# First stage of a decoder step: fillers ahead of the input products removed, constants and late loads moved behind the input weights

**Trace summary.** The page is one execution under the profiler, slowest core; times in us unless marked ns, Lnnn a source line. Parts: engine busy times, 40 slices in busy tenths (PEclk is TensorE's granted clock), DMA queues, the critical chain, the costliest instruction groups (busy, mean ns, idle before and its releaser), DMA issues.

```text
span 1333.8 us, 26606 instructions
## 1 busy us (share of the span) xinstructions
PE 1097.1 (82%) x11514; PEld 683.8 (51%) x11514; DVE 505.7 (38%) x1338; ACT 317.0 (24%) x799; POOL 59.3 (4%) x87
## 2 busy tenths in 40 slices
PE   9999989956957758599999999979758659677687
PEld 7776645523524424257876667546324325333356
DVE  4893442211212212226587872713112213122145
ACT  4564221100101100015234651311101101101123
POOL 0120000000000000000200100000000000000000
PEclk9999988977968978799998999989878879878899
DMA  9636499999999999999503558899999999999991
GB/s 334 189 139 277 154 428 426 426 428 426 427 427 427 426 427 426 424 410 328 200 29 144 216 199 347 318 425 427 426 428 425 429 425 428 427 426 425 426 367 39
DMA packets 63647, 464.19 MB, mean 348 GB/s; under 512 B 17908, under 2 KB 29265, under 8 KB 36110
## 3 DMA queue, kind: packets, MB, share of 16 engines
q1 hardware_dynamic: 54382, 338.36, 62.2%
q0 software_dynamic: 8992, 123.74, 22.3%
q10 hardware_dynamic: 144, 0.26, 0.1%
HBM read 460.80 MB, written 2.49 MB: 347 GB/s over the span
## 4 chain that ended last, share of the span: by engine, by line
PE 50%; DMA 39%; DVE 4%; issue 3%; ACT 2%; SPq 2%; DVEq 0%
DMA area<-in_w_exp_up_dram 35%; PE ps L1039 13%; PE ps L1053 5%; PE ps L1362 4%; PE ps L2065 4%; PE ps L2704 3%; PE ps L2284 2%; DMA area<-in_conv_w_in_dram 2%; PE ps L941 2%; PE ps L3003 2%; DMA area<-in_w_exp_down_dram 2%; PE ps L591 2%; PE ps L2946 1%; PE ps L1570 1%; PE ps L2674 1%
## 5 line engine op out<-in xcount | busy, mean ns | idle before, releaser
L1039 PE MATMUL ps<-area,uT 128*32 128x256 f32 x2560 | 174.7, 432 | 95.5 <-DMA area<-in_w_exp_up_dram 91.7
L1039 PE MATMUL ps<-area,xsT 128*32 128x256 f32 x2048 | 147.3, 451 | 87.6 <-DMA area<-in_w_exp_up_dram 85.6
L1889 DVE TENSOR_TENSOR hidden<-silu,ps 128x128 f32<-128x128 f32 x72 | 20.7, 288 | 469.2 <-ACT silu L1739 467.3
L1039 PEld LDWEIGHTS ps<-area,uT 128*32 128x32 f32 x2560 | 88.9, 124 | 178.2 <-DMA area<-in_w_exp_up_dram 101.3
L1053 PE MATMUL ps<-area,hiddenT 128*32 128x256 f32 x2304 | 146.3, 395 | 24.0 <-issue 19.9
L1039 PEld LDWEIGHTS ps<-area,xsT 128*32 128x32 f32 x2048 | 75.5, 129 | 156.7 <-DMA area<-in_w_exp_up_dram 92.7
L1739 ACT ACTIVATE silu<-ps 128x128 f32<-128x128 f32 x72 | 19.9, 277 | 450.6 <-PE ps L1039 450.6
L1794 DVE COPY y<-ps 32x256 f32<-32x256 f32 x140 | 58.2, 416 | 179.9 <-PE ps L1053 177.9
L1053 PEld LDWEIGHTS ps<-area,hiddenT 128*32 128x32 f32 x2304 | 70.3, 112 | 89.9 <-issue 37.6
L1362 PE MATMUL ps<-sel,u_rows 128*128 128x256 f32 (+1 forms) x384 | 109.7, 412 | 1.9 <-ACT xsT L1699 1.9
L1725 ACT COPY y<-ps 32x256 f32<-32x256 f32 x140 | 51.2, 366 | 160.3 <-PE ps L1053 159.5
(11 more groups left out here) (421 smaller groups left out, 1268.2 us busy)
## 6 DMA issues: line engine op xcount, KB each, us to landing
area<-in_w_exp_gate_dram SPq DMA_DIRECT2D x60, 2048.0 KB, 26.0
area<-in_w_exp_up_dram SPq DMA_DIRECT2D x60, 2048.0 KB, 32.5
area<-in_w_exp_down_dram POOLq DMA_DIRECT2D x50, 2048.0 KB, 15.3
area<-in_w_exp_down_dram SPq DMA_DIRECT2D x12, 2048.0 KB, 21.3
area<-in_conv_w_in_dram SPq DMA_DIRECT2D x8, 1024.0 KB, 21.7
area<-in_w_exp_gate_dram SPq DMA_DIRECT2D x8, 1024.0 KB, 14.3
area<-in_w_exp_up_dram SPq DMA_DIRECT2D x8, 1024.0 KB, 16.9
area<-in_w_ple_gate_dram SPq DMA_DIRECT2D x8, 1024.0 KB, 17.5
```

What stands on the lines that cost most here:

```text
L1039: last = pe.matmul(s.ps[SLOT * j:SLOT * (j + 1), bank, 0:2 * P].rearrange("p (a f) -> p a f", a=2), xT[:, k, :], up[:, :, k, j * P:(j + 1) ...
```

**Starting point.**

| | us |
|---|---|
| median of 3 runs | 1337.82 |
| lowest and highest | 1336.83, 1341.6 |
| the profiled execution's own time | 1335.44 |
| its span | 1333.8 |
| TensorE busy in it | 1097.1 (82%) |
| VectorE busy | 505.7 (38%) |
| ScalarE busy | 317.0 (24%) |
| chain that ended last | PE 50%, DMA 39%, DVE 4% |

**Task.**

```python
def conv_module(u, ctx, w_in, b_in, w_dw, b_dw, ln_g, ln_b, w_out, b_out):
    a = u @ w_in + b_in
    z = a[..., :D_MODEL] * jax.nn.sigmoid(a[..., D_MODEL:])
    full = jnp.concatenate([ctx.astype(z.dtype), z], axis=1)
    y = lax.conv_general_dilated(full, w_dw[:, None, :].astype(z.dtype), window_strides=(1,), padding='VALID',
                                 dimension_numbers=('NWC', 'WIO', 'NWC'), feature_group_count=D_MODEL) + b_dw
    n = layernorm(y, ln_g, ln_b)
    out = jax.nn.silu(n) @ w_out + b_out
    return out, full[:, -(CONV_W - 1):]

for i in range(DEPTH):                      # run_group, DEPTH = 2, the first layer has the convolution
    u = rmsnorm(h, g_mix[i])
    out = conv_module(u, ...)               # second layer: latent attention
    h = h + out
    h = h + hier_moe(rmsnorm(h, g_ffn[i]), ...)
    h = ple_add(h, p[i], g_ple[i], ...)
```

**Modification.** The 16 products of ones ahead of the input products go. The constants (all but the first 128 columns, which were loaded before) are issued behind the eighth block of `w_in` instead of behind the fourth. SyncE then waits for the sixth block of `w_in` to be in before it issues the cache rows, the layer inputs and all that follows.

```diff
@@ -494,11 +494,10 @@
             sp.dma_start(tap_rows, io["conv_w_dw"][0]).then_inc(s.taps_in.sem, 16)
-            for k in range(4):
+            for k in range(DC):
                 load_conv_in(sp, s, io, k)
             sp.dma_start(s.const[:, P:NCONST], io["constants"][:, P:NCONST]).then_inc(s.const_in.sem, 16)
-            for k in range(4, DC):
-                load_conv_in(sp, s, io, k)
+            sp.wait_ge(s.win_in[5].sem, s.win_in[5].at(16))
             io_ctx = io["cache_conv"][0].rearrange("b k d -> (b k) d")
             early = [(ctx_rows, io_ctx.rearrange("(i p) d -> p i d", p=120))]
@@ -557,8 +556,6 @@
             pe.wait_ge(s.turned_out_dve.sem, DC // 2 + 1)
             pe.wait_ge(s.turned_out_act.sem, DC // 2 + 1)
-            for k in range(16):
-                pe.matmul(s.ps[:, 7, 0:P], s.ones[:], s.ones[:], start=True, stop=True)
             for k in range(DC):
                 own = (s.raw_act, s.raw_dve)[k % 2]
                 pe.wait_ge(own.sem, own.at(k // 2 + 1))
```

**Predicted.** It took the one DMA queue feeding the input products as the bound. Terms 0.4 + 1.0 + 2.0 - 1.6 gave 1.8 us, of which 1.2 us was kept: 1336.6 us, range 1333.4 to 1339.8 us.

**Effect.** The kernel needs nearly the same time, 0.45% more.

| | before | changed |
|---|---|---|
| median, us | 1339.45 (7 runs) | 1345.74 (7 runs) |
| lowest and highest, us | 1336.83, 1341.95 | 1342.16, 1352.64 |
| ratio of the runs | | 1.0045, interval 1.0026 to 1.0063 |
| span of the profiled execution, us | 1333.8 | 1340.5 |

The changed kernel is slower by about 6.0 us (0.0045 of 1339.45), with 3.5 to 8.4 us as the interval; the two profiled executions differ by 6.7 us.

What follows compares the result with a forecast made beforehand.

Steps and rivals of the forecast that it cites:

- a change of -1.2 us: Whole kernel: the part kept of a summed gain of 1.8 us, since loads may still come last once; 1336.6 us predicted.
- constants in at about 30 us: First stage: VectorE's diagonals, at 27.99 us before the change, wait for the constants until about 30 us.
- The bound on VectorE: First stage: after the constants, 5 us of diagonals and 5 us of norm, done near 40 us, inside the products' end.
- The strongest way to a slower kernel: First stage: half clock holds through several blocks and late constants make VectorE last; some 4 us, or 1341.8 us.
- the 4 us named for both together: First stage: loss if half clock lasts several blocks and VectorE finishes last, giving 1341.8 us.
- The chance of 0.02: Whole kernel: probability given to slower, beside 0.05 for faster by over 0.5% and 0.93 for within 0.5%.
- No fillers: gain of 0.4 us less 1.6 us for the half clock: Before the input products: fillers cover a data wait, removal gains at most 0.4 us; products starting at half clock cost 1.6.
- First weights 1 us sooner: Input DMA queue: without constants and cache rows sharing it, first weights land about 1 us sooner.
- Waits ahead of the sixth and seventh block gone: Input products: TensorE's idle time of 1.77 and 0.19 us before these blocks vanishes, entered as 2.0 us.
- the 1.8 us of the sum: First stage: total gain, 0.4 + 1.0 + 2.0 - 1.6 us, of which 1.2 us was kept.
- Late loads needed only after 51 us: Behind the first stage: the late loads are not needed until after 51 us.
- What the stage gains passes on whole: First stage to kernel end: its gain arrives in full, as expert weights are asked for when its projections end.

**Why the prediction was wrong.**

**The cause of the measured outcome.** The constants, issued behind the last block of weights, landed at 38.8 us. VectorE needs them for the diagonal matrices and has 9.10 us of work between its start on them at 38.91 us and the first scaling of the early products, which came at 48.01 us instead of 43.03. TensorE had ended those products at 42.69 us, waited 6.13 us, and did the next 32 products at half clock, in 9.34 us instead of 7.39. Together that is 6.9 us in the profiled execution. With the constants alone put back behind the fourth weight block the first scaling was at 43.09 us and the time 0.9995 of that before (interval 0.9970 to 1.0020), against 1.0045 for the full change. The forecast was a change of -1.2 us, the measured one is +6.0 us.

**The step that failed: constants in at about 30 us.** The prediction put the landing near 30 us, with no working beside it, and so let VectorE be done just inside the end of the products. The measured 38.8 us is nearly 9 us later. The trace of the kernel before already spoke against it. There the constants stood behind four blocks:

```profile
L499 SPq DMA_DIRECT2D const<-in_constants_dram x1: 443/443/443, 5.1 to 5.1; - x1
DMA to landing us min/median/max: 1.9/11.5/21.2
```

The 21.2 us are those of this load, so it landed at 26.3 us. Four more blocks of 1 MB (4.2 MB) ahead of it, at the 424 GB/s that the queue moved from 20 to 24 us, take some 10 us, which gives a landing near 36 us as an estimate. And of the eight blocks the last, issued at 7.7 us, took 32.0 us and landed at 39.7 us; a load behind it on the same queue had little chance to be in at 30. In the changed kernel the eighth block landed at 37.0 us and the constants 1.8 us behind it, 30.0 and 31.1 us after their issue.

How much was in by 30 us is seen in the packets of the constants, 128 of 4,980 bytes. Ends of packets after the end of the first one, in us, worked out from the packets of the traces:

```
                   64th   120th   121st   128th
kernel before      1.21    2.47    7.69    9.01
changed kernel     1.24    3.40    9.79   11.20
```

The first packet ended at 16.9 us in the kernel before and at 26.9 us in the changed one, 10 us later, as four more blocks ask. In both, 120 packets are through within 3.4 us, in the changed kernel by 30.3 us, and the last 8, one sixteenth, come 5 to 8 us behind them. One share of the load lags, and the load counts as landed only with it: soon after 30 us 15 sixteenths of the constants were in, but VectorE was released at 38.8. The Trainium skill, page "DMA: Bandwidth & Descriptors", section "Why a DMA increments its semaphore by 16 and not by 1", says that a DMA is shared among up to 16 engines that finish independently, and that only the full count tells that all data is in; the 8 packets of 128 above, one sixteenth, agree with such a split. Why this one share lags was not looked into.

**The bound on VectorE was sound and used with the wrong landing.** 10 us of work from the constants to the first scaling were forecast (5 for the diagonals and 5 for the norm), and 9.10 us measured. By that and the end of the products, 42.7 us, a landing up to about 33.7 us should be free, an estimate. With the constants behind the sixth block VectorE had them at 31.33 us, did wait for them, and the time was still 0.9985 of that before (0.9967 to 1.0003). The strongest way to a slower kernel was half right: late constants did make VectorE the last, but the half clock did not hold through several blocks, and the 4 us named for both together were too few. The chance of 0.02 was for a kernel slower by over 0.5%, which the measured 0.45% is not; it says little of how likely this way was held to be.

**No fillers: gain of 0.4 us less 1.6 us for the half clock.** That they only covered a wait for data was right: the products started at 17.67 us, against 17.72. TensorE idled 5.86 us ahead of them, not some 4, and the half clock held for nearly the whole first block (0.50 to 22 us), so it cost more than was said, 2.25 us (5.09 against 2.84). It took the place of waits of 1.96 us for the sixth and seventh block, and nothing of it reached the end. With the fillers put back and the constants left last, the first block took 2.84 us again and the kernel still 1.0048 of the time before (1.0028 to 1.0068). The Trainium skill, page "TensorE: Matmul & The Clock Gate", section "Part 1: The HAM clock gate", says that the throttled state is the default and activity releases it; the trace agrees, with a granted clock of 0.50 from 18 to 20 us behind 5.86 us of idling.

**First weights 1 us sooner: wrong.** The first block landed 14.1 us after its issue at 3.43 us, at 17.5 us, against 17.4 before. The constants and the cache rows stood behind it in the queue in the kernel before too, so their move took nothing out of its way.

**Waits ahead of the sixth and seventh block gone: right, but worth little.** Both waits, 1.96 us together, are gone. The half clock took 2.25 us and small differences gave the rest, so that the early products ended 0.24 us sooner. Without the fillers the 1.8 us of the sum were not there even if the constants had been in time: with these alone put back, the first scaling stood at 43.09 us against 43.03.

**Late loads needed only after 51 us: right.** In the changed kernel the products that read the cache rows follow the 32 products behind the scaling at 58.17 us without a wait.

**What the stage gains passes on whole: for a loss only partly borne out.** In the two profiled executions 6.9 us at 60 us are 6.9 us at 614 us and 6.7 us at the end. Held against runs: with 44 products of ones put ahead of the last block in the kernel before, 9.42 us of delay at full clock cost 9.4 us (6.8 to 12.1); with 22 of them, 4.74 us cost 2.7 us (0.9 to 4.4); and the changed kernel with 27 products of ones in TensorE's wait, which held the clock and left the stage 5.04 us late, cost 0.5 us (-2.1 to 3.1). Holding the clock saves 1.95 us in the stage. In the time it saved 5.5 us, with some 1.9 to 9.1 us as the interval (an estimate from the intervals of both ratios), so that it saves more than in the stage is not shown.

**What stays open** is how the measured 6.0 us divide between the late scaling and the half clock that follows from it. Both come from the late constants, as putting these back removes both. Whether and where a delay of 5 us is partly made up for further on was not found; the one profiled execution of each of the two kernels with such a delay does not show it (spans of 1338.6 and 1339.7 us against 1333.8), and a single execution says little: with 9.42 us of delay it had a span of 1350.0 us, 16.2 us more. Even without a delay executions differ by as much: with the constants alone put back, six of ten took 1334.19 to 1335.28 us and four 1340.52 to 1341.85 us. One hint at what differs: with the fillers back and the constants last, the profiled execution had a second stretch at half clock, at the layer norm's sums, which took 5.51 us instead of 3.83 (first the sums in the changed kernel, then in this one):

```profile
114.94 3.83 PE L858 MATMUL ps<-uT,ones 128*128 128x264 f32 x16 [1.45 <-ACT uT L868]
```

```profile
115.90 5.51 PE L860 MATMUL ps<-uT,ones 128*128 128x264 f32 x16 [1.45 <-ACT uT L870]
```

Stretches of this one (busy PE, PEld, DVE, ACT, POOL; granted clock; DMA share; GB/s):

```profile
116.00:118.00 2.00, 2.00 (x5) 1.55 (x6) 1.79 (x6) 2.00 (x7) 0.00 (x0) 0.54 0.97 401
118.00:120.00 2.00, 2.00 (x7) 1.60 (x6) 0.00 (x0) 1.53 (x2) 0.00 (x0) 0.60 1.03 442
```

In the changed kernel the same sums, behind the same wait of 1.45 us, ran at 1.00. So the clock can be lost far behind the first stage too. Whether the shift of the stage brought it about, and in how many executions it comes, one profile does not show.

**What to carry to other kernels.**

Before a load is moved to the end of a queue, take its landing from the measured landings, its own and those of the loads it will stand behind (here 26.3 us plus four blocks, and 39.7 us for the last block), and not from when most of its bytes should be in. Add the work that its reader still has to do before someone waits for it: here landing at 38.8 us and 9.1 us of work made a table of 0.64 MB what the stage waits for. Products that fill a wait to hold the clock are worth something only where TensorE is then the last: 2.25 us of half clock cost nothing while later blocks had to be waited for, and 27 of them in the new wait ahead of the scaling brought back 1.95 us in the stage. A move has a free range, and it is enough to stay inside it: behind the sixth of eight loads the constants cost nothing, behind the eighth 6 us.

**What the runs showed of the hardware that was not expected.**

A load of 128 equal packets in a full queue had 120 of them through within 3.4 us of the first, and the last eight 5 to 8 us after those, in the kernel before and in the changed one alike.

TensorE's clock was lost in one execution far behind the changed stage: with the fillers back and the constants last, 16 products took 5.51 us instead of 3.83 at 116 us, behind the same wait of 1.45 us that left the clock at 1.00 in the changed kernel.

Delays of the first stage at full clock of 4.74 and 9.42 us cost 2.7 us (0.9 to 4.4) and 9.4 us (6.8 to 12.1). The smaller one is thus less than whole by a narrow margin, and the intervals do not rule out that both cost the same share.
